# Hybrid encoder layer on eight cores: order of the first loads, two groups of constants, and the place of the context square

## The chip, the cores and the metric

One Trainium2 chip. The same program runs on 8 of its cores at once, each on its own share of the frames and on one running stream; the cores exchange nothing. The metric is device microseconds of the slowest core. A core has TensorE (PE; its weight loads are PEld), VectorE (DVE), ScalarE (ACT), GpSimd (POOL) and SyncE (SP). DMAs are asked for by SP (one queue) and by POOL (another, on which weights are cast from f32 to bf16 on the way); both run on the same 16 DMA engines.

## The reference

One layer of a streaming encoder: RMSNorm, one input projection, stick-breaking attention with 8 heads of 128 beside a short gated convolution, RMSNorm of each, an output projection, and a gated feed-forward network. What matters here is the beginning, in which the keys and values of 4096 context frames are made:

```python
hn = rmsnorm(x, g_norm1)                       # x * rsqrt(mean(x*x) + eps) * g
proj = hn @ w_in
q, k, v, gb, gc, hc = split(proj)
q = rmsnorm(q.reshape(B, T, 8, 128), g_q)
k = rmsnorm(k.reshape(B, T, 8, 128), g_k)
o_attn = stick_breaking_blocks(q, k_all, v_all, P)
u = gc * hc;  o_conv = gb * conv3_causal(u)
x = x + concat(rmsnorm(o_attn), rmsnorm(o_conv)) @ w_out
x = x + (silu(h2 @ w_gate) * (h2 @ w_up)) @ w_down      # h2 = rmsnorm(x)
```

## The kernel before, in words

`build` allocates memory and calls two stages. `stage_front` has two phases: phase A (functions `a_sp`, `a_pool`, `a_pe`, `a_act`, `a_dve`, one for each engine) makes keys, values and queries; the middle phase (`m_...`) does attention and convolution. `stage_rear` does the output projection and the feed-forward network. Each engine runs its own program in order and stops at `wait_ge(semaphore, value)`; nothing but these waits orders the engines among each other.

**Jobs.** Phase A is a list of jobs (lines 147 to 156). Context tile t of 512 frames (t = 0 to 7) has 16 jobs: 8 K jobs, one for each head (16 matmuls of 512 columns, line 535), then 8 V jobs (line 540). Tile 8 is the 64 sample frames. 24 Q jobs follow. After each K job ScalarE squares the keys (`squares`, line 685), TensorE sums the squares over the head with a matmul against ones in the middle of the next job (`key_sums`, line 498), ScalarE makes the factor out of it with a Ln and an Exp (`factor`, lines 692 and 696), and VectorE multiplies (`norm`, lines 800 and 802) and SP stores. After a V job ScalarE copies the values (`values`, line 716, and for the own frames also line 708). The keys have three PSUM buffers, the values two.

**Pieces.** A context tile is made of four pieces of 128 frames, so there are 33 pieces a (the last one is the sample). Each has five events: `sq`, ScalarE squares the whole piece, 128 x 2048 (line 668); `ss`, TensorE sums the squares in 16 small matmuls against ones (`sums`, line 491); `r`, ScalarE makes the factor (lines 673 and 678); `h0` and `h1`, VectorE writes the two halves of the normalized piece (line 779). The table `ev` (lines 178 to 194) hangs each event on a job J of an earlier tile; the events of the first four pieces hang on J = -1, ahead of all jobs:

```python
base, step = tile_start[t] - 16, 4
for i in range(4 if t < 8 else 1):
    a = 4 * t + i
    put(base + step * i - 1, "sq", a)
    put(base + step * i, "ss", a)
```

Within a job TensorE does `ss` ahead of the job's matmuls (line 506); ScalarE does `r`, then `factor` of the job before, then `squares` or `values` of this job, which wait for its last matmul, and `sq` at the end (lines 722 to 736). `sums` waits for the square of its piece (line 487); there is one buffer of squares, so `sq` of a piece also waits for the `sums` of the piece before (line 667).

**Loads.** There are two buffers for pieces. SP loads piece a + 2 (`load_x`, line 286) when it comes to the job of `h1` of piece a and that event is done; in the same loop over jobs it issues the stores of keys and values (`store_k`, `store_v`). Ahead of the loop SP asks for g1T, for pieces 0 and 1, and for 13 more constants (lines 322 to 326). All 14 constants count on one semaphore, `s_c0`, and TensorE (line 500) and VectorE (line 811) wait for all of them before they begin. Phase A itself reads four of them: `onesb`, `g1T`, `gqT`, `gkT`. POOL asks for the eight weight chunks of K (`wk`), two ahead of two memsets and six behind them, and for the V weights (`wv`) in four loads, without any wait between them (lines 369 to 377); then it copies the last block of each tile (line 381) as the tiles are done.

Of the kernel before, what the change touches and what calls it, by code (L numbers as in the profile page):

```python
# [85 lines left out]
def stage_front(nc, d, sb, ps, sem, mix, regf, oacc, cacc, onesb, g2T):  # L86
    with contextlib.ExitStack() as es:
        identb = sb("identb", [128, 128], BF, es); negTb = sb("negTb", [128, 128], BF, es); negUb = sb("negUb", [128, 128], BF, es)
        maskpb = sb("maskpb", [128, 256], BF, es); masksb = sb("masksb", [128, 1024], BF, es)
        g1T = sb("g1Ts", [128, 16], F32, es); gqT = sb("gqTs", [128, 1], F32, es); gkT = sb("gkTs", [128, 1], F32, es)  # L90
# [12 lines left out]
        wk = [regf[:, h * 2048:(h + 1) * 2048].rearrange("p (k n) -> p k n", n=128) for h in range(8)]  # L103
# [76 lines left out]
        def put(J, what, a):  # L180
            ev.setdefault(J, []).append((what, a))
# [4 lines left out]
        for t in range(1, 9):  # L186
            base, step = tile_start[t] - 16, 4
            for i in range(4 if t < 8 else 1):
                a = 4 * t + i
                put(base + step * i - 1, "sq", a)  # L190
                put(base + step * i, "ss", a)
                put(base + step * i, "r", a)
                put(base + step * i + step // 4, "h0", a)
                put(base + step * i + step // 2, "h1", a)

        def cols(a):
            return 128 if a < 32 else 64

        s_c0 = sem("cs"); s_gq = sem("gq"); s_x = [sem("x0"), sem("x1")]; s_wk = [sem(f"wk{i}") for i in range(8)]; s_wv = [sem("wv0"), sem("wv1")]
        s_wq = [sem(f"wq{i}") for i in range(8)]  # L200
        s_xq = sem("xq"); s_ss = sem("ssx"); s_lx = sem("lx"); s_rx = sem("rx"); s_hh = sem("hh"); s_h = sem("hT"); s_hc = sem("hc")
        s_K = sem("K"); s_kq = sem("kq"); s_N = sem("N"); s_ln = sem("lnk"); s_rk = sem("rk"); s_kn = sem("kn")
# [4 lines left out]
        i = 0  # L207
# [4 lines left out]
        i = 0  # L212
# [7 lines left out]
        i = 0  # L220
# [54 lines left out]
        for c in range(24):  # L275
            release += [(s_c, c + 1), (s_u, c + 1), (s_co, c + 1)]

        consts = (("g1T", g1T), ("gqT", gqT), ("gkT", gkT), ("onesb", onesb), ("ident", identb), ("negT", negTb), ("negU", negUb),
                  ("maskp", maskpb), ("masks", masksb), ("gaT", gaT), ("gcT", gcT), ("cwT", cwT), ("scT", scT), ("g2T", g2T))


        def a_sp(sp):
            kd, vd = d["k_keep"], d["v_keep"].rearrange("h p b c -> p h b c")
            vp = d["v_p"].rearrange("(i p m) n -> i m p n", p=64, m=2)

            def load_x(a):
                if a >= 2:
                    sp.wait_ge(s_h, a - 1)
                src = d["x_ctx"][a] if a < 32 else d["x_smp"][:, :, :]
                sp.dma_start(out=xs[a % 2][:, :, :cols(a)], in_=src).then_inc(s_x[a % 2], 16)  # L290

            def store_k(J):
                kind, t, h = jobs[J]
                n = no[J]
                if kind != "K":
                    return
                o = n_own[t, h]
                sp.wait_ge(s_kn, n + 1)
                if t < 8:
                    sp.dma_start(out=kd[h, :, t * 512:(t + 1) * 512], in_=kst[o % 4]).then_inc(s_ks[o % 4], 16)  # L300
                    sp.dma_start(out=d["k_pT"][t, h], in_=kown[o % 4]).then_inc(s_ko[o % 4], 16)
                else:
                    sp.dma_start(out=d["k_sT"][h], in_=kown[o % 4][:, :64]).then_inc(s_ko[o % 4], 16)

            def store_v(J):
                kind, t, a = jobs[J]
                if kind != "V":
                    return
                half, q, m = a
                sp.wait_ge(s_ve, no[J] + 1)  # L310
                if t < 8 and m == 1:
                    v = n_vst[t, half, q]
                    sp.dma_start(out=vd[:, half * 4:(half + 1) * 4, 2 * t + q, :],
                                 in_=vst[v % 4].rearrange("p h m c -> p h (m c)")).then_inc(s_vs[v % 4], 16)
                if (t, a) in v_own:
                    v = v_own[t, a]
                    if t < 8:
                        sp.dma_start(out=vp[t, m, :, half * 512:(half + 1) * 512], in_=v32[v % 2][64:128, :]).then_inc(s_vo[v % 2], 16)
                    else:
                        sp.dma_start(out=d["v_s"][:, half * 512:(half + 1) * 512], in_=v32[v % 2][0:64, :]).then_inc(s_vo[v % 2], 16)  # L320

            sp.dma_start(out=g1T[:], in_=d["g1T"][:, :]).then_inc(s_c0, 16)
            load_x(0)
            load_x(1)
            for nm, t in consts[1:]:
                sp.dma_start(out=t[:], in_=d[nm][:, :]).then_inc(s_c0, 16)
            for J in range(-1, NJ + 2):
                if 0 <= J - 1 < NJ:
                    store_v(J - 1)
                if 0 <= J - 2 < NJ:  # L330
                    store_k(J - 2)
                for what, a in ev.get(J, ()):
                    if what == "h1" and a + 2 < NP:
                        load_x(a + 2)

        def stored(eng, kinds):
            if "k" in kinds:
                for i in range(4):
                    eng.wait_ge(s_ks[i], 16 * 16)
            if "v" in kinds:  # L340
                for i in range(4):
                    eng.wait_ge(s_vs[i], 16 * ((NVS - 1 - i) // 4 + 1))
# [25 lines left out]
        def a_pool(pool):  # L368
            pool.dma_start(out=wk[0], in_=d["w_inc"][8]).then_inc(s_wk[0], 16)
            pool.dma_start(out=wk[1], in_=d["w_inc"][9]).then_inc(s_wk[1], 16)  # L370
            pool.memset(knew[:], 0.0).then_inc(s_z, 1)
            pool.memset(vnew[:], 0.0).then_inc(s_z, 1)
            for h in range(2, 8):
                pool.dma_start(out=wk[h], in_=d["w_inc"][8 + h]).then_inc(s_wk[h], 16)
            for i in range(2):
                for j in range(2):
                    pool.dma_start(out=wv[i][:, j * 8:(j + 1) * 8, :], in_=d["w_v"][i][:, j * 8:(j + 1) * 8, :]).then_inc(s_wv[i], 16)
            for t in range(9):
                if t < 8:
                    pool.wait_ge(s_h, 4 * t + 4)  # L380
                    pool.tensor_copy(out=hown[:, :, t * 130:(t + 1) * 130], in_=hT[t % 2][:, :, 382:512]).then_inc(s_hc, 1)
                else:
                    pool.wait_ge(s_h, 33)
                    pool.tensor_copy(out=hown[:, :, 1040:1104], in_=hT[0][:, :, 0:64]).then_inc(s_hc, 1)
            for h in range(8):
                pool.wait_ge(s_K, no[at["K", 8, h]] + 1)
                pool.dma_start(out=wk[h], in_=d["w_inc"][h]).then_inc(s_wq[h], 16)

        def m_pool(pool):
# [36 lines left out]
            def attn_out(sq):  # L426
# [21 lines left out]
                else:  # L448
# [3 lines left out]
                    pool.wait_ge(s_ps, 2)  # L452
                    pool.tensor_tensor(out=oacc[:, 1024:1088], in0=osq[:, 0:64], in1=osq[:, 64:128], op=ALU.add).then_inc(s_sum, 1)

            pool.wait_ge(s_V, nv)
            for i in range(4):
                load_w(i)
# [26 lines left out]
        def a_pe(pe):  # L484
# [12 lines left out]
                    pe.wait_ge(s_ln, n - 1)  # L497
                pe.matmul(pN[n % 2][:, :w], lhsT=onesb[:, :], rhs=ksq[n % 2][:, :w], start=True, stop=True).then_inc(s_N, 1)

            pe.wait_ge(s_c0, 16 * len(consts))  # L500
            for what, a in ev[-1]:
                if what == "ss":
                    sums(a)
# [1 line left out]
            for J, (kind, t, a) in enumerate(jobs):  # L505
# [15 lines left out]
                if kind == "V":  # L521
                    if n >= 2:
                        pe.wait_ge(s_ve, n - 1)
                    out = pV[n % 2]
                else:
                    if n >= 3:
                        pe.wait_ge(s_kn, n - 2)
                    out = pK[n % 3]
# [26 lines left out]
        def m_pe(pe):  # L555
# [71 lines left out]
            def conv(count):  # L627
                for _ in range(count):
# [15 lines left out]
                    if kk == 15:  # L644
                        ins.then_inc(s_G, 1)

            scores(0)
            for it in range(NU + 3):
                if it + 1 < NU:
# [118 lines left out]
        def a_dve(dve):  # L768
# [39 lines left out]
                    dve.scalar_tensor_tensor(out=knew[:, h, :64], in0=src[:, :64], scalar=gkT[:, :], in1=r[:, :64],  # L808
                                             op0=ALU.mult, op1=ALU.mult).then_inc(s_kn, 1)

            dve.wait_ge(s_c0, 16 * len(consts))
            dve.tensor_scalar(out=gqT[:, :], in0=gqT[:, :], scalar1=float(128.0 ** -0.5), scalar2=None, op0=ALU.mult).then_inc(s_gq, 1)
            dve.wait_ge(s_gq, 1)
            for what, a in ev[-1]:
# [12 lines left out]
        def m_dve(dve):  # L827
# [35 lines left out]
            def conv_gate(c):  # L863
# [11 lines left out]
                else:  # L875
                    dve.tensor_tensor(out=o[:, 0:256].rearrange("p (b t) -> p b t", t=128),
                                      in0=pb[:, 0:260].rearrange("p (b t) -> p b t", t=130)[:, :, 2:130], in1=T, op=ALU.mult)
                    dve.tensor_tensor(out=o[:, 256:320], in0=pb[:, 260:324], in1=t1[:, 256:320], op=ALU.mult).then_inc(s_co, 1)

            dve.wait_ge(s_ve, nv)  # L880
            stored(dve, "v")
            for i in range(2):
                dve.wait_ge(s_vo[i], 16 * ((NVO - 1 - i) // 2 + 1))
            for it in range(NU + 3):
# [19 lines left out]
                if it >= 3 and units[it - 3]['last']:  # L904
                    sq = units[it - 3]['seq']
# [14 lines left out]
        with nc.Block() as blk:  # L920
            @blk.sync
            def _(sp):
                a_sp(sp)
                m_sp(sp)

            @blk.gpsimd
            def _(pool):
                a_pool(pool)
                m_pool(pool)

            @blk.scalar
            def _(act):
                a_act(act)
                m_act(act)

            @blk.vector
            def _(dve):
                a_dve(dve)
                m_dve(dve)

            @blk.tensor
            def _(pe):
                a_pe(pe)
                m_pe(pe)
# [369 lines left out]
```

## Time and profile before

| | us |
|---|---|
| median of three runs | 2549.16 |
| lowest and highest of them | 2500.05 and 2641.01 |
| the profiled execution, whole | 2494.97 |
| its span on the slowest core, first to last instruction | 2493.4 |
| spans of all cores | 2478.3 to 2493.4 |
| PE busy, share of the span | 2156.2, 86% |
| ACT busy | 776.6, 31% |
| DVE busy | 943.8, 38% |
| POOL busy | 313.0, 13% |

The profile is that of one execution on its slowest core. Times in the rows are counted from the first instruction of the span. Matmuls are pipelined, so the busy time of PE isn't PE at its peak. PEclk is the clock that was granted to TensorE, as a share of its full 2.4 GHz; its lower level is 1.2 GHz. In a timeline, the brackets give the idle time of the engine ahead of the instruction and what ended it.

### The profile page before, as it was taken

To read this page: it belongs to the slowest core of one execution; us is meant where nothing else is said; L and a number is where in the kernel's file an instruction comes from. 1 tells how busy PE (TensorE), PEld (TensorE's weight loads), DVE (VectorE), ACT (ScalarE), POOL (GpSimd) and SP (SyncE) were. 2 spreads that over 40 slices of the span, in tenths; PEclk is the share of its full clock that TensorE was granted. 3 is DMA by queue.
4 is the path that set the end of the run, shared out by engine and by line. 5 is a ranking of instruction groups with operands and counts; after the bars stand their busy time and mean duration, and the time that the engine had idled before them with its cause. 6 is when DMAs were issued, how large, how long until landed. Compare 5 with 4: busy or idle time off the path is not lost. (4 is left out here: it accounts for less than half of the span.)

```text
span 2493.4 us, 39055 instructions; the slowest of 8 cores (2478.3 to 2493.4 us)
## 1 busy us (share of the span) xinstructions
PE 2156.2 (86%) x13535; PEld 1255.3 (50%) x13535; DVE 943.8 (38%) x2101; ACT 776.6 (31%) x1383; POOL 313.0 (13%) x407
## 2 busy tenths in 40 slices
PE   0588888888879988888843989999999999999999
PEld 0333333344436554444422555666666666666666
DVE  0433332243202888888842553333333333200000
ACT  0334443344325777777642322111110110000000
POOL 1000000000010233333421341000000000000000
PEclk9999999999989999999965999999999999999999
DMA  9233323333162222222566794334335553155552
GB/s 175 98 93 100 99 79 102 92 90 100 49 117 54 60 69 68 60 61 60 94 111 125 166 207 113 68 72 79 70 68 92 101 98 68 45 124 124 124 124 69
DMA packets 95310, 234.78 MB, mean 94 GB/s; under 512 B 14096, under 2 KB 47376, under 8 KB 88464
## 3 DMA queue, kind: packets, MB, share of 16 engines
q0 software_dynamic: 28224, 119.55, 27.7%
q1 hardware_dynamic: 66896, 112.74, 14.7%
q8 instruction: 113, 1.85, 0.3%
q14 instruction: 77, 0.63, 0.1%
HBM read 308.26 MB, written 43.53 MB: 141 GB/s over the span
## 5 line engine op out<-in xcount | busy, mean ns | idle before, releaser
L1120 PE MATMUL pA<-hb,wg 128*128 128x364 bf16 (+1 forms) x2112 | 346.0, 317 | 0.0
L1132 PE MATMUL pC<-hb,wu 128*128 128x364 bf16 (+1 forms) x2112 | 346.0, 317 | 0.0
L1148 PE MATMUL pSS<-reg,mix 128*128 128x364 bf16 (+1 forms) x2112 | 324.6, 317 | 0.0
L1132 PEld LDWEIGHTS pC<-hb,wu 128*128 128x128 bf16 x2112 | 206.7, 98 | 117.8
L1148 PEld LDWEIGHTS pSS<-reg,mix 128*128 128x128 bf16 x2112 | 206.6, 98 | 117.8
L1120 PEld LDWEIGHTS pA<-hb,wg 128*128 128x128 bf16 x2112 | 206.4, 98 | 118.0
L535 PE MATMUL pS<-mix,reg 128*128 128x512 bf16 (+1 forms) x1152 | 250.2, 372 | 15.3 <-DVE knew L808 15.2
L540 PE MATMUL bk<-reg,mix 128*128 128x512 bf16 (+1 forms) x1056 | 254.4, 404 | 0.0
L1182 ACT ACTIVATE sg<-tg 128x364 f32<-128x364 f32 x132 | 66.8, 507 | 572.0 <-DVE tg L1226 572.0
L642 PE MATMUL bk<-hown,reg 128*128 128x390 bf16 (+1 forms) x1152 | 237.1, 320 | 9.0 <-DVE loc L872 9.0
L491 PE MATMUL bk<-reg,onesbs 128*128 128x128 bf16 (+1 forms) x528 | 43.9, 250 | 174.7 <-ACT reg L668 108.8
L745 ACT ACTIVATE reg<-pS 128x1024 bf16<-128x1024 f32 (+2 forms) x209 | 172.0, 824 | 53.7 <-PE pS L582 47.5
L535 PEld LDWEIGHTS pS<-mix,reg 128*128 128x128 bf16 x1152 | 108.3, 102 | 141.0 <-issue 29.2
L540 PEld LDWEIGHTS bk<-reg,mix 128*128 128x128 bf16 (+1 forms) x1056 | 109.0, 104 | 136.3 <-issue 27.6
L779 DVE SCALAR_TENSOR_TENSOR mix<-reg,g1Ts 128x128 bf16<-128x128 f32 (+1 forms) x528 | 141.5, 344 | 84.9 <-ACT reg L678 84.9
L1226 DVE TENSOR_TENSOR tg<-pA,rb 128x364 f32<-128x364 f32 x132 | 70.7, 536 | 256.2 <-PE pA L1120 249.7
L889 DVE SCALAR_TENSOR_TENSOR reg<-reg 128x512 bf16<-128x512 bf16 (+2 forms) x209 | 124.7, 597 | 76.5 <-ACT reg L745 75.7
L642 PEld LDWEIGHTS bk<-hown,reg 128*128 128x128 bf16 x1152 | 110.1, 98 | 84.9 <-issue 14.4
L800 DVE SCALAR_TENSOR_TENSOR reg<-pS,gkTs,loc 128x128 f32<-128x128 f32 x64 | 22.5, 351 | 328.3 <-ACT loc L696 328.3
L1232 DVE TENSOR_TENSOR su<-pC,rb 128x364 f32<-128x364 f32 x132 | 70.7, 536 | 191.8 <-PE pC L1132 191.8
L902 DVE TENSOR_TENSOR loc<-reg 128x1024 bf16<-128x1024 bf16 (+2 forms) x209 | 138.2, 661 | 11.3 <-ACT reg L753 8.7
L1241 DVE TENSOR_TENSOR hb<-pSS,hb 128x364 f32<-128x364 f32 (+1 forms) x48 | 25.7, 536 | 298.0 <-PE pSS L1148 298.0
(136 smaller groups left out, 2333.9 us busy)
## 6 DMA issues: line engine op xcount, KB each, us to landing
reg<-x_ctx SPq DMA_DIRECT2D x32, 1024.0 KB, 6.1
wg<-w_gatec POOLq DMA_DIRECT2D x44, 512.0 KB, 5.6
wu<-w_upc POOLq DMA_DIRECT2D x44, 512.0 KB, 7.6
mix<-w_downc POOLq DMA_DIRECT2D x16, 1408.0 KB, 12.3
reg<-w_inc POOLq DMA_DIRECT2D x40, 512.0 KB, 9.5
reg<-x_ownT SPq DMA_DIRECT2D x16, 544.0 KB, 6.8
x_keep<-reg SPq DMA_DIRECT2D x16, 544.0 KB, 7.8
hb<-x_keep SPq DMA_DIRECT2D x16, 544.0 KB, 4.4
```

The costliest lines, as they stand in the source:

```text
L535: ins = pe.matmul(out[:, :w_], lhsT=wk[a][:, k, :], rhs=hT[t % 2][:, k, :w_], start=k == 0, stop=k == 15)
L540: ins = pe.matmul(out[:R, :], lhsT=lhs, rhs=wv[half][:, k, :], start=k == 0, stop=k == 15)
L642: ins = pe.matmul(pX[k % 2][:, :n], lhsT=wc[i % 4][:, kk, :], rhs=hown[:, kk, T0:T0 + n], start=kk == 0, stop=kk == 15)
L745: act.activation(out=ef[it % 4][:, 0:3:2, c0:512], in_=pS[it % 2][:, :, c0:512], func=AF.Exp).then_inc(s_E, 1)
L779: ins = dve.scalar_tensor_tensor(out=hT[t % 2][:, k, i * 128:i * 128 + n], in0=xs[a % 2][:, k, :n], scalar=g1T[:, k:k + 1], in1=rbx[a % 2] ...
L889: dve.scalar_tensor_tensor(out=e[:, 1, c0:512], in0=e[:, 0, c0:512], scalar=1.0, in1=e[:, 2, c0:512], op0=ALU.add, op1=ALU.mult).then_inc( ...
L902: dve.tensor_tensor(out=wt[ui % 3][:, :, c0:512], in0=ef[ui % 4][:, 0:2, c0:512], in1=rr[ui % 2][:, c0:512].unsqueeze(1).to_broadcast([128 ...
L1120: ins = pe.matmul(pA[k % 2][:, :n], lhsT=wg[f % 3][:, kc, :], rhs=hb[:, kc, T0:T0 + n], start=kc == 0, stop=kc == 15)
L1132: ins = pe.matmul(pC[k % 2][:, :n], lhsT=wu[f % 3][:, kc, :], rhs=hb[:, kc, T0:T0 + n], start=kc == 0, stop=kc == 15)
L1148: ins = pe.matmul(pS[ct][:, :n], lhsT=wd[mo % 3][:, f, :], rhs=aT[:, f, T0:T0 + n], start=f == 0, stop=f == NF - 1)
L1226: dve.tensor_tensor(out=tg[b][:, :n], in0=pA[b][:, :n], in1=rb[ct][:, :n], op=ALU.mult).then_inc(s_t, 1)
L1232: dve.tensor_tensor(out=su[b][:, :n], in0=pC[b][:, :n], in1=rb[ct][:, :n], op=ALU.mult).then_inc(s_s2, 1)
```

## The change

Pieces: `sq` hangs on job J - 2 of its `ss` instead of J - 1, but on no job ahead of -1. Constants: the four that phase A reads go out behind piece 0 and ahead of piece 1 and count on `s_c0`; the other ten go out when SP comes to job 12 and count on a new semaphore, `s_c1`, for which POOL, TensorE and VectorE wait at the head of the middle phase. Weights: POOL waits for piece 1 ahead of `wk[2]`, for piece 2 ahead of `wk[4]`, and for piece 3 ahead of the V weights.

```diff
-                put(base + step * i - 1, "sq", a)
+                put(max(base + step * i - 2, -1), "sq", a)
...
-        consts = (("g1T", g1T), ("gqT", gqT), ("gkT", gkT), ("onesb", onesb), ("ident", identb), ("negT", negTb), ("negU", negUb),
+        first = (("onesb", onesb), ("gkT", gkT), ("gqT", gqT), ("g1T", g1T))
+        later = (("ident", identb), ("negT", negTb), ("negU", negUb),
                   ("maskp", maskpb), ("masks", masksb), ("gaT", gaT), ("gcT", gcT), ("cwT", cwT), ("scT", scT), ("g2T", g2T))
...
-            sp.dma_start(out=g1T[:], in_=d["g1T"][:, :]).then_inc(s_c0, 16)
             load_x(0)
+            for nm, t in first:
+                sp.dma_start(out=t[:], in_=d[nm][:, :]).then_inc(s_c0, 16)
             load_x(1)
-            for nm, t in consts[1:]:
-                sp.dma_start(out=t[:], in_=d[nm][:, :]).then_inc(s_c0, 16)
             for J in range(-1, NJ + 2):
+                if J == 12:
+                    for nm, t in later:
+                        sp.dma_start(out=t[:], in_=d[nm][:, :]).then_inc(s_c1, 16)
...
             pool.memset(vnew[:], 0.0).then_inc(s_z, 1)
+            pool.wait_ge(s_x[1], 16)
             for h in range(2, 8):
+                if h == 4:
+                    pool.wait_ge(s_x[0], 32)
                 pool.dma_start(out=wk[h], in_=d["w_inc"][8 + h]).then_inc(s_wk[h], 16)
+            pool.wait_ge(s_x[1], 32)
...
-            pe.wait_ge(s_c0, 16 * len(consts))
+            pe.wait_ge(s_c0, 16 * len(first))
...
-            dve.wait_ge(s_c0, 16 * len(consts))
+            dve.wait_ge(s_c0, 16 * len(first))
```

The waits for `s_c1`, `wait_ge(s_c1, 16 * len(later))`, stand ahead of `pool.wait_ge(s_V, nv)` in `m_pool`, of `scores(0)` in `m_pe` and of `dve.wait_ge(s_ve, nv)` in `m_dve`.

## Rows read from the trace of the kernel before

**Rows 1.** Page, part 2: 40 slices of the span, in tenths

```profile
PE   0588888888879988888843989999999999999999
...
PEclk9999999999989999999965999999999999999999
```

**Rows 2.** Waits of TensorE: waiter, releaser, us in total, times, longest us

```profile
PE bk L491 <- ACT reg L668: 108.8, 32, 8.8
PE bk L491 <- DMA g2Ts<-g2T: 65.9, 1, 65.9
```

**Rows 3.** Windows: stretch, its length, busy us of each engine, granted clock, DMA

```profile
97.50:648.00 550.50, 464.17 (x2298) 216.40 (x2296) 174.63 (x560) 218.46 (x336) 13.45 (x7) 0.93 0.31 91
...
648.00:705.00 57.00, 57.00 (x272) 25.89 (x269) 11.20 (x32) 21.07 (x36) 1.04 (x1) 1.00 0.18 53
...
1520.00:2493.00 973.00, 970.49 (x6318) 617.73 (x6316) 226.02 (x444) 70.84 (x140) 51.95 (x98) 1.00 0.42 88
```

**Rows 4.** Line 668 from 97 to 660 us: who waited for it (us, times)

```profile
  PE bk L491: 86.3, 28
```

**Rows 5.** Timeline, a piece behind a K job: start us, us, engine, line [idle before]

```profile
107.64 3.62 PE L535 MATMUL pS<-mix,reg 128*128 128x512 bf16 x16
...
113.35 0.60 ACT L685 ACTIVATE reg<-pS 128x512 bf16<-128x512 f32 x1 [0.35 <-PE pS L535]
...
113.84 1.90 ACT L668 ACTIVATE reg<-reg 128x2048 bf16<-128x2048 f32 x1
...
116.00 1.25 PE L491 MATMUL bk<-reg,onesbs 128*128 128x128 bf16 x16 [2.80 <-ACT reg L668]
...
120.83 0.60 ACT L692 ACTIVATE loc<-bk 128x512 f32<-128x512 f32 x1 [2.74 <-PE bk L498]
```

**Rows 6.** Timeline, a piece behind a V job (same columns)

```profile
612.57 12.25 PE L540 MATMUL bk<-reg,mix 128*128 128x512 bf16 x56
...
625.25 0.59 ACT L708 ACTIVATE loc<-bk 64x512 f32<-64x512 f32 x1 [2.53 <-PE bk L540]
...
626.35 1.90 ACT L668 ACTIVATE reg<-reg 128x2048 bf16<-128x2048 f32 x1
...
628.50 1.71 PE L491 MATMUL bk<-reg,onesbs 128*128 128x128 bf16 x16 [3.69 <-ACT reg L668]
```

**Rows 7.** Line 290, loads of x pieces: the whole run, then 60 to 700 us

```profile
DMA to landing us min/median/max: 4.8/6.1/13.9
...
DMA to landing us min/median/max: 4.8/6.1/7.5
```

**Rows 8.** Timeline of the start (columns as in rows 5)

```profile
1.51 0.89 SPq L290 DMA_DIRECT2D reg<-x_ctx  x2
...
3.87 0.95 SPq L326 DMA_DIRECT2D onesbs<-onesb  x1
...
4.86 0.55 SPq L326 DMA_DIRECT2D identb<-ident  x1
...
9.64 1.91 ACT L668 ACTIVATE reg<-reg 128x2048 bf16<-128x2048 f32 x1
...
65.88 1.86 PE L491 MATMUL bk<-reg,onesbs 128*128 128x128 bf16 x16 [65.88 <-DMA g2Ts<-g2T]
...
73.02 15.69 SPq L290 DMA_DIRECT2D reg<-x_ctx  x3
...
79.04 1.91 ACT L668 ACTIVATE reg<-reg 128x2048 bf16<-128x2048 f32 x1 [5.77 <-DMA reg<-x_ctx]
...
97.52 6.40 PE L535 MATMUL pS<-mix,reg 128*128 128x512 bf16 x24
```

**Rows 9.** DMA, 0 to 70 us: queue's packets, MB, share; issues, KB, us to landing

```profile
q0 software_dynamic: 1728, 8.39, 70.3%
...
onesbs<-onesb SPq DMA_DIRECT2D x1, 32.0 KB, 21.9
identb<-ident SPq DMA_DIRECT2D x1, 32.0 KB, 24.3
```

More of the change, by code:

```diff
@@ L197, in cols @@
             return 128 if a < 32 else 64
-        s_c0 = sem("cs"); s_gq = sem("gq"); s_x = [sem("x0"), sem("x1")]; s_wk = [sem(f"wk{i}") for i in range(8)]; s_wv = [sem("wv0"), sem("wv1")]
+        s_c0 = sem("cs0"); s_c1 = sem("cs1"); s_gq = sem("gq"); s_x = [sem("x0"), sem("x1")]; s_wk = [sem(f"wk{i}") for i in range(8)]; s_wv = [sem("wv0"), sem("wv1")]
         s_wq = [sem(f"wq{i}") for i in range(8)]
@@ L453, in attn_out @@
                     pool.tensor_tensor(out=oacc[:, 1024:1088], in0=osq[:, 0:64], in1=osq[:, 64:128], op=ALU.add).then_inc(s_sum, 1)
+            pool.wait_ge(s_c1, 16 * len(later))
             pool.wait_ge(s_V, nv)
@@ L645, in conv @@
                         ins.then_inc(s_G, 1)
+            pe.wait_ge(s_c1, 16 * len(later))
             scores(0)
@@ L878, in conv_gate @@
                     dve.tensor_tensor(out=o[:, 256:320], in0=pb[:, 260:324], in1=t1[:, 256:320], op=ALU.mult).then_inc(s_co, 1)
+            dve.wait_ge(s_c1, 16 * len(later))
             dve.wait_ge(s_ve, nv)
```

## The prediction

> **What bounds the kernel now.** I read the spans of the cores first: all eight lie within 15.1 us (the table), so one core tells the story of all. The page's 40 slices of 62.3 us come next: TensorE does nothing in the first slice, about eight tenths in slices three to eleven, and nine or more in the rear, with the granted clock in its full tenth nearly everywhere [rows 1]. So the rear half is bound by matmuls and can't move; the front is where time lies idle. The third view is TensorE's waits [rows 2]: line 491, the sums of a context piece's squares, has the two largest, once 65.9 us for the last constant (g2T, which that matmul never reads) and 108.8 us in 32 waits for ScalarE's square of the piece (line 668). The fourth view says what the stage should cost: from 97.5 to 648 us TensorE is busy 464 of 550 us at a granted clock of 0.93, while in the one tile that has no sums (648 to 705) it is busy 57.0 of 57.0 us at 1.00 [rows 3]. The edit touches both waits.
>
> **Part 1, the square moved ahead.** Of the 108.8 us, 86.3 us in 28 waits lie behind 97 us [rows 4]; the other 22.5 us belong to the first pieces and to part 2. (Piece 4's square stood at job -1 and stays there.) The reason for the wait is the order on ScalarE. Its square stands behind the evacuation of job J-1, which needs job J-1's last matmul, and TensorE wants it right after that matmul. On a K job TensorE ends at 113.20, ScalarE squares the keys at 113.35, the piece at 113.84 for 1.90 us, and the sums start at 116.00, 2.80 us late [rows 5]. On a V job it is two copies and then the square: TensorE ends at 624.81, the copies start at 625.25, the square at 626.35, the sums at 628.50, 3.69 us late [rows 6]. One job earlier, the same 2.80 to 3.69 us pass while TensorE runs job J-1. A K job is 16 matmuls in 3.62 us plus a key sum [rows 5], so 0.8 us is spare. A V job is 12.25 / 56 x 16 = 3.50 us [rows 6], so between nothing and 0.24 us stays of each. 14 of the 28 stand behind V jobs: 0 to 3.4 us stay, and I take 1.4 (0.1 each). Gain: 86.3 - 1.4 = 84.9 us.
>
> What else is queued behind the square on ScalarE is the factor of the key job before it, two passes of about 0.60 us [rows 5], and the next squares. The square is done 2.54 us after its job's end (113.20 to 115.74), the factor needs the key sum from the middle of the next job (about 2 us in) and so moves by some 0.5 us, ends near 4.2 us, and the next keys are squared near 4.8 us. Their key sum is due in the middle of job J, at 3.67 + 0.9 + 1.8 = 6.4 us. So nothing is late next: ScalarE has 1.6 us to spare there, VectorE's norm of that job comes 0.5 us later into a triple buffer. If that cover failed, each of the 14 K places would lose what lies over 1.6 us. The square also needs its piece one job sooner. The load is issued behind the h1 of the piece two before, about three jobs (10.5 us) ahead of the new place, and lands in 4.8 to 7.5 us once the start is over [rows 7]; 3 us are spare.
>
> The clock. Over those 550.5 us the granted clock is 0.93, that is, one seventh of the time at 1.2 GHz instead of 2.4; the tile without gaps has 1.00 [rows 3]. Seven tiles take 550.5 / 7 = 78.6 us; less 86.3 / 7 = 12.3 us of waits 66.3; the tile without sums takes 57.0, and four sums at the higher level would be about 0.9 us each: 60.6. What is left, 5.7 us a tile, 40 us in all, is work at the lower level; by the clock alone it is 0.07 x 550.5 = 38.5. Bounds: 0 (the low stretches stay) and 40; I take 38, as the row nearest to the new stage is the tile without gaps.
>
> **Part 2, the first loads.** Now: SP issues both pieces at 1.5 us, ScalarE squares the first at 9.64, but TensorE's first sums start at 65.88, when the last of 14 constants has landed; K job 0 starts at 97.52, 31.6 us later [rows 8]. New: the wait is for four constants that stand right behind piece 0. Floor for the first sums: the square's end, 11.6 us. Ceiling: two small constants asked for one after the other landed at 3.87 + 21.9 = 25.8 and 4.86 + 24.3 = 29.2 us, 3.4 us apart, while weights ran on the other queue [rows 8, 9]; four of them behind piece 0, which is there at 9.64, give 9.6 + 4 x 3.4 = 23.2. Only two weight loads instead of twelve are now beside them, so about half of the four steps is contended: 9.6 + 2 x 3.4 = 16.4 at most half-way, and as piece 0 was there before its square began I take 15.5.
>
> The chain from there is the same 31.6 us, plus what later pieces lose. Piece 1 now stands behind the constants, 3 us. Pieces 2 and 4 each wait for a buffer and are then on the path; alone a piece took 6.0 us (73.02 to the square at 79.04) [rows 8], beside weights at worst 13.9 [rows 7], now that POOL lets weights go in the same gaps: 0 to 8 us each. K job 0 then starts between 15.5 + 31.6 + 3 = 50 and 66; I take 56, as POOL's three waits keep most of the weights behind the piece that is due. Gain: 97.5 - 56 = 41.5 us (31 to 47).
>
> A sentence of the Trainium skill bears on this ("DMA: Bandwidth & Descriptors", Queues, rings and completion order): each engine takes from its queues in turn, packet by packet. By that rule a piece beside weights gets every other turn whatever waits were put in, and the start would be the 66 and the time 2343; the step of 3.4 us between the constants looks like it.
>
> POOL's new waits hold wk2 to wk7 and the V weights; what stands behind them there is only the copy of tile 0's last block, which needs all four pieces anyway. The weights take 70.3% of 70 us = 49 us of all engines [rows 9], six pieces at most 6.1 us each [rows 7]: 86 us at the latest for everything if the queues stay fed, while the first half of the V weights is due at 56 + 8 x 3.67 + 0.9 = 86 and the second 14 us later. Stores of K jobs run beside the tail. I put 0 to 10 us for both and take 3. The ten later constants go out on SP at job 12, behind one V job's stores; at 3.4 us each or less that delays a store whose buffer is wanted four jobs (14 us) later, once: 0 to 10 us, taken as 0. They are needed 600 us later.
>
> **Sum.** 2494.97 us of the profiled execution (span 2493.4 and 1.6 around it) - 84.9 - 38 - 41.5 + 3 = 2333.6, say 2334 us, 6.5% below. That execution is 54 us (2.1%) below the median of the three runs, 2549.16, and 5 us below the lowest; the sum holds against 2494.97, and a median drawn as the old one was could stand as much higher (2388).
>
> **Rivals.**
> 1. The clock doesn't come back. For it: the low stretches recur through the whole stage. Against it: 1.00 in the tile without gaps and in 973 us of the rear at full load [rows 3]. Time: 2334 + 38 = 2372. The Trainium skill has a rule to that effect ("TensorE: Matmul & The Clock Gate", Part 1): a die's clock is held down while three or more of its cores run dense matmuls. The rear here, with eight cores at it, doesn't show it.
> 2. The start stays bound by transfers: the pieces and weights share 16 engines that were full for the first 60 us anyway, so K job 0 comes no sooner than the waits for pieces and V weights allow. Priced with every bound at its bad end: 66, V weights and stores 10, constants 10: 2334 + 10 + 7 + 10 = 2361.
> 3. The square is still in the way at V jobs, where it has no spare time: if the late copies push it by 1.7 us, half the old wait, at 14 places, with half of the clock's gain gone: 2334 + 24 + 19 = 2377.
> 4. Slower: ScalarE, which works in order, now stops for the piece itself. If a piece lands over 11 us after its issue, the square holds the factor and squares behind it and TensorE runs dry on keys. It decides the sign from about 11 + 164 / 28 = 17 us of landing; at 20 us it is 28 x 9 = 252 us, 2334 + 252 = 2586. For it: the 13.9 us at the start. Against it: after the start none of the 31 took over 7.5 [rows 7].
>
> **How the numbers follow.** Forecast 0.77, rival 1 0.08, rival 2 0.07, rival 3 0.04, rival 4 0.02, several at once to about no change 0.02. The low end takes every bound at its good side: 86.3 + 40 + 47, 2322, and 0.5% for the scatter between cores: 2310. The high end takes rivals 1 to 3 in and the offset of a median: 2390. Under a tenth lies above. A difference of 2% is about what can be told from no change here: faster by more than that 0.95 (all but rival 4 and the mixtures), within 0.03, slower 0.02.
>
> **What would show it.** Right: first sums near 15 us, K job 0 near 56; the wait of line 491 for ScalarE down from 108.8 to about 20 us, all at the start; granted clock of the K and V tiles 0.99 or more, each tile about 61 us; the stage behind it unchanged in length. Wrong: sums that wait for x loads or the square at V jobs; key sums (line 498) that wait for ScalarE, which have 1.6 us now; V jobs of tile 0 that wait for weights (line 520); a clock still near 0.93.

## The result, and the profile after

The changed kernel takes 2338.45 us (median of four runs) where 2334 were forecast; the ratio to the kernel before is 0.9318, 95% interval 0.9245 to 0.9392. Run again beside experiments on another chip it took 2330.85 us, ratio 0.9346 (0.9333 to 0.9358). Runs in which the cores of one die had a lower granted clock and took longer are left out of the ratios, so one experiment below, the one group of constants, stands with two runs and no interval.

In the profiled execution (2337.52 us, span 2335.7) the 40 slices of the page now show work from the first slice on, and TensorE busy in 90% or more of slices two to nine [rows 1]:

```profile
PE   1999999996988888887449899999999999999999
...
PEclk9999999997999999998569999999999999999999
```

TensorE's waits (waiter, releaser, us in total, times, longest us) are for a square of ScalarE's and for a constant, as in [rows 2], but of other sizes:

```profile
PE bk L499 <- ACT reg L677: 34.7, 4, 17.5
...
PE bk L499 <- DMA g1Ts<-g1T: 16.4, 1, 16.4
```

Lines have moved on by eight or nine, so 499 is 491 and 677 is 668. The wait for the last constant that counts, g2T before and g1T now, went from 65.9 us to 16.4. Of 32 waits for the square four are left, all ahead of K job 0; the 28 behind it, 86.3 us [rows 4], are gone to the last one. The windows of the tiles with sums, of the tile without, and of the rear (stretch, length, busy us of each engine, granted clock, DMA):

```profile
60.00:485.00 425.00, 425.00 (x2279) 204.10 (x2277) 174.65 (x560) 213.61 (x334) 13.47 (x7) 1.00 0.46 126
485.00:542.00 57.00, 57.00 (x280) 26.09 (x279) 11.20 (x32) 22.57 (x39) 1.04 (x1) 1.00 0.20 56
...
1362.00:2335.00 973.00, 970.80 (x6320) 617.92 (x6318) 225.84 (x444) 70.53 (x139) 51.93 (x98) 1.00 0.42 87
```

Against [rows 3] the first line is the news: TensorE is busy in all of 425 us at a granted clock of 1.00, where it was busy 464 of 550 at 0.93. The other two are as before.

How the square is hidden is seen in the timeline at a V job (start us, us, engine, line; a bracket tells idle time), to be held against [rows 6]:

```profile
103.75 0.59 ACT L717 ACTIVATE loc<-bk 64x512 f32<-64x512 f32 x1 [2.86 <-PE bk L548]
...
104.85 1.90 ACT L677 ACTIVATE reg<-reg 128x2048 bf16<-128x2048 f32 x1
...
107.00 1.05 PE L499 MATMUL bk<-reg,onesbs 128*128 128x128 bf16 x16
107.20 0.59 ACT L717 ACTIVATE loc<-bk 64x512 f32<-64x512 f32 x1 [0.45 <-PE bk L548]
```

The square ends at 106.75 and the sums start at 107.00 with no idle time ahead of them; ScalarE is idle for 0.45 us before the next copies. So at V jobs the cover just reaches, by 0.25 us. At a K job, to be held against [rows 5], it reaches by 1 us, from 136.22 to 137.18:

```profile
134.32 1.90 ACT L677 ACTIVATE reg<-reg 128x2048 bf16<-128x2048 f32 x1
...
137.18 1.06 PE L499 MATMUL bk<-reg,onesbs 128*128 128x128 bf16 x16
...
137.49 0.60 ACT L694 ACTIVATE reg<-pS 128x512 bf16<-128x512 f32 x1
...
139.80 0.38 PE L506 MATMUL bk<-reg,onesbs 128*128 128x512 bf16 x1
```

The start, the same view, against [rows 8]:

```profile
1.51 0.42 SPq L325 DMA_DIRECT2D onesbs<-onesb  x1
...
9.46 1.91 ACT L677 ACTIVATE reg<-reg 128x2048 bf16<-128x2048 f32 x1
...
16.41 1.87 PE L499 MATMUL bk<-reg,onesbs 128*128 128x128 bf16 x16 [16.41 <-DMA g1Ts<-g1T]
...
32.27 1.91 ACT L677 ACTIVATE reg<-reg 128x2048 bf16<-128x2048 f32 x1 [8.47 <-DMA reg<-x_ctx]
...
56.42 1.91 ACT L677 ACTIVATE reg<-reg 128x2048 bf16<-128x2048 f32 x1 [14.54 <-DMA reg<-x_ctx]
...
60.24 7.09 PE L543 MATMUL pS<-mix,reg 128*128 128x512 bf16 x24
```

The first sums start 49.5 us earlier, K job 0 only 37.3. In between ScalarE waits 8.5 us for piece 2 and 14.5 us for piece 4.

The spans add up as follows. Start (to K job 0): 97.52 to 60.24, 37.3 us less. Front (K job 0 to the first K job of tile 7, at 648.05 before and at 486.90 now): 550.5 to 426.7, 123.9 us less, of which 86.3 are the waits and the other 37.6 matmuls that run faster, the clock. The rest: 1845.4 to 1848.8, 3.5 us more. Together 157.7 us, the difference of the spans 2493.4 and 2335.7. Each of them is that of its slowest core; on the mean of the eight cores the rest takes 1840.4 us before and 1839.3 now, so the 3.5 us are the spread between cores and not the change.

### The profile page after: what moved, and what is told of

The parts are those of the page before. It is cut to its first block and busy times, and to the rows that moved or that the text cites. A ratio compares the mean times of both kernels' runs of the same rounds, so it can differ in the third digit from the quotient of the medians.

```text
span 2335.7 us, 39061 instructions; the slowest of 8 cores (2311.1 to 2335.7 us)
## 1 busy us (share of the span) xinstructions
PE 2120.7 (91%) x13535; PEld 1245.4 (53%) x13535; DVE 944.4 (40%) x2101; ACT 772.7 (33%) x1383; POOL 313.6 (13%) x407
## 5 line engine op out<-in xcount | busy, mean ns | idle before, releaser
L543 PE MATMUL pS<-mix,reg 128*128 128x512 bf16 (+1 forms) x1152 | 241.5, 363 | 16.2 <-DVE knew L817 16.1
L548 PE MATMUL bk<-reg,mix 128*128 128x512 bf16 (+1 forms) x1056 | 233.1, 380 | 0.0
L548 PEld LDWEIGHTS bk<-reg,mix 128*128 128x128 bf16 (+1 forms) x1056 | 103.2, 98 | 121.4 <-issue 1.2
L762 ACT ACTIVATE reg<-bk 128x512 bf16<-128x512 f32 (+2 forms) x209 | 104.5, 500 | 97.9 <-PE bk L599 88.7
```

The source lines that it names most:

```text
L543: ins = pe.matmul(out[:, :w_], lhsT=wk[a][:, k, :], rhs=hT[t % 2][:, k, :w_], start=k == 0, stop=k == 15)
L548: ins = pe.matmul(out[:R, :], lhsT=lhs, rhs=wv[half][:, k, :], start=k == 0, stop=k == 15)
L762: act.activation(out=rr[ui % 2][:, c0:512], in_=pR[:, c0:512], func=AF.Exp).then_inc(s_R, 1)
```

## The experiments

All edits are against the changed kernel unless said otherwise.

**The square alone.** The kernel before with one line.

```diff
-                put(base + step * i - 1, "sq", a)
+                put(max(base + step * i - 2, -1), "sq", a)
```

> The kernel before with one edit: the square of each piece one job ahead; loads and constants as before. If the two parts add up, it takes 125 us off (86 of waits, 38 of clock): 2495 - 125 = 2370 us, the first sums still at 66 us, the front from K job 0 to the last piece's sums about 427 us instead of 550. If the square needed the earlier start to be of use, the gain would be under 100 us, 2395 or more.

Measured 2370.51 us, ratio 0.9503 (0.9489 to 0.9516). The window of the front:

```profile
97.50:523.00 425.50, 425.50 (x2292) 204.41 (x2290) 174.62 (x560) 214.04 (x334) 13.46 (x7) 1.00 0.39 117
```

The old start at 97.5 us, then the same 425 us without a gap at full clock as in the changed kernel. This part is worth 124 us by itself and needs nothing of the other.

**The loads alone.**

```diff
-                put(max(base + step * i - 2, -1), "sq", a)
+                put(base + step * i - 1, "sq", a)
```

> The changed kernel with the square back at the job before its sums; loads, constants and POOL's waits as changed. If the parts add up, only the start moves, 37 us: 2495 - 37 = 2458 us, with 28 waits of line 499 behind the start, 86 us, and a granted clock of 0.93 in the tiles. If the clock's return came from the loads and not from the gaps, the clock would be 1.00 and the time about 2420.

Measured 2455.04 us, ratio 0.9838 (0.9822 to 0.9853). The window of its front and its waits (the second line from the view of the waits):

```profile
62.00:610.00 548.00, 459.45 (x2237) 215.30 (x2277) 174.58 (x560) 216.48 (x334) 13.45 (x7) 0.93 0.34 98
...
PE bk L499 <- ACT reg L677: 121.2, 32, 16.8
```

Of the 121.2 us, 34.6 are the four waits of the start and 86.6 the 28 behind it. With the new loads and the old gaps the clock is at 0.93 again: the loads have no part in it. On this chip the kernel before took 2494.95 us, so the parts are worth 124.4 and 39.9 us, 164.3 together; beside the second run of the changed kernel, on another chip, the whole was worth 2493.98 - 2330.85 = 163.1. They add.

**Half of the gaps back.** The square at J - 1 for the pieces whose sums stand behind a V job.

```diff
-                put(max(base + step * i - 2, -1), "sq", a)
+                put(max(base + step * i - (1 if i in (0, 3) else 2), -1), "sq", a)
```

> The changed kernel with the square back at J - 1 for the 14 pieces whose sums stand behind a V job, and at J - 2 for the other 14. 14 waits of 3.4 us come back: 47 us. If gaps pull the clock down, about half of the low stretches come back too, 18 us: 2338 + 65 = 2403 us, granted clock near 0.96 in the tiles. If the clock needs all 28 gaps, or comes from something else, 2385 and a clock of 1.00.

Measured 2397.68 us, ratio 0.9602 (0.9587 to 0.9618), 59 to 67 us above the changed kernel's two results. Its waits and its front:

```profile
PE bk L499 <- ACT reg L677: 81.6, 18, 15.7
...
60.00:540.00 480.00, 432.37 (x2201) 207.90 (x2242) 174.61 (x560) 212.49 (x330) 12.82 (x7) 0.96 0.41 112
```

Of the 81.6 us, 34.5 are the four waits of the start, 47 the 14 that were put back; 0.04 x 480 = 19 us are the clock, worked out from the window. So half of the gaps bring half of the loss of clock. With the two runs above this shows that the lower level came from the gaps. Where it sits is seen in the kernel before, right behind the gap of [rows 5]: eight matmuls take 3.41 us, where sixteen of the same shape took 3.62 at 107.64.

```profile
117.05 3.41 PE L535 MATMUL pS<-mix,reg 128*128 128x512 bf16 x8
```

**Three and four jobs ahead.** `- 3` and `- 4` in the same line.

> The changed kernel with the square at J - 3. If one job ahead already hides all of it, nothing is left to gain: 2338 us within 5, no waits of line 499 behind the start. Rival 4 in small: the piece is wanted one job (3.5 us) sooner and had 3 us to spare by the prediction, less as it now lands in 7.6 us instead of 6.1; then ScalarE waits for pieces, 0 to 1.5 us each, and TensorE loses up to 20 us: 2345 to 2358.

> The changed kernel with the square at J - 4. At J - 3 nothing was gained or lost, so a cover of one job is enough; at J - 4 the piece is wanted about 3.5 us before it can be there, by the prediction's count of jobs and the 7.5 us of a load. If rival 4 is a real mechanism, ScalarE now waits for pieces at the K places (about 1 to 4 us each, 14 to 21 places), keys are squared late, and TensorE loses 10 to 60 us: 2348 to 2398. If ScalarE's slack swallows it, 2338 within 5.

Three ahead: 2331.77 us, ratio 0.9335 (0.9320 to 0.9349), no wait of line 499 behind the start and 0.7 us of ScalarE for a piece, once. Four ahead: 2335.05 us, ratio 0.9355 (0.9341 to 0.9370), beside 0.9346 (0.9333 to 0.9358) of the changed kernel on that chip, so no difference that these runs can tell. What ScalarE and TensorE wait for from 60 to 500 us in it:

```profile
ACT reg L677 <- DMA reg<-x_ctx: 11.8, 13, 4.8
...
PE bk L506 <- ACT reg L694: 5.2, 2, 4.0
```

Here is rival 4 as a mechanism: ScalarE stops for the piece, 13 times. But the price is 5.2 us of TensorE in two places; ScalarE's spare time takes the rest. The 10 to 60 us that were expected of it didn't come.

**Without POOL's waits.** The three `pool.wait_ge(s_x[...])` lines taken out.

> The changed kernel without POOL's three waits: all twelve weight loads go out at once. If engines take from both queues in turn and the waits keep weights behind the pieces, constants and pieces 1, 2 and 4 come later, K job 0 at 64 to 70 us instead of 60, the time 4 to 10 us longer. If only the total of bytes binds (rival 2), K job 0 stays at 60 us within 2 and the time is unchanged; if the waits leave engines idle, it is shorter.

**One group of constants.** The ten later constants right behind piece 1, and both engines wait for them at the start; POOL's waits stay.

```diff
             load_x(1)
+            for nm, t in later:
+                sp.dma_start(out=t[:], in_=d[nm][:, :]).then_inc(s_c1, 16)
             for J in range(-1, NJ + 2):
-                if J == 12:
-                    for nm, t in later:
-                        sp.dma_start(out=t[:], in_=d[nm][:, :]).then_inc(s_c1, 16)
...
             pe.wait_ge(s_c0, 16 * len(first))
+            pe.wait_ge(s_c1, 16 * len(later))
...
             dve.wait_ge(s_c0, 16 * len(first))
+            dve.wait_ge(s_c1, 16 * len(later))
```

> The changed kernel with the ten later constants sent behind piece 1 and waited for by TensorE and VectorE at the start again; POOL's waits stay. If the group is what counts, the first sums wait for 14 constants and piece 1, some 10 steps of 1 to 3.4 us behind 19 us: 30 to 50 us instead of 16.4, K job 0 at 70 to 85, the time 12 to 27 us longer. If POOL's waits are what counts, the constants run nearly alone and the first sums start at 22 us or less, the time within 5 us of 2338.

Without POOL's waits: 2341.11 us, ratio 0.9382 (0.9368 to 0.9395), 3 to 10 us above the changed kernel's two results, which weren't taken beside it. One group: 2335.2 us in both runs. The first sums and K job 0 in the timelines, without POOL's waits:

```profile
20.56 1.86 PE L495 MATMUL bk<-reg,onesbs 128*128 128x128 bf16 x16 [20.56 <-DMA g1Ts<-g1T]
...
67.49 6.51 PE L539 MATMUL pS<-mix,reg 128*128 128x512 bf16 x23 [0.22 <-issue]
```

and with one group:

```profile
21.73 1.87 PE L498 MATMUL bk<-reg,onesbs 128*128 128x128 bf16 x16 [21.73 <-DMA g2Ts<-g2T]
...
60.21 6.64 PE L543 MATMUL pS<-mix,reg 128*128 128x512 bf16 x24
```

Both start their sums later than the changed kernel, by 4 and by 5 us. With the weights held back K job 0 comes at 60.21 all the same; without that at 67.5. So the group of four constants is worth nothing once POOL waits, and, with the new order of loads, 30 us (97.5 to 67.5) if it doesn't; POOL's waits, with the new order of loads, are worth 37 us alone. The new order is in both runs, so its own share isn't known. The two edits cure one thing, weights that go out ahead of all else, and together they bring 37 us and not 67.

**What holds piece 4.** First the V weights behind piece 4 instead of piece 3:

```diff
-            pool.wait_ge(s_x[1], 32)
+            pool.wait_ge(s_x[0], 48)
```

> The changed kernel with the V weights held until piece 4 has landed, instead of piece 3. Piece 4 landed 14.5 us after its issue in the changed kernel, beside V weights. If it was they that held it, it lands in 8 to 10 us, K job 0 at 54 to 56 instead of 60, no V job waits for weights, and the time is 5 us shorter. If it was the K weights, which are still ahead of it, K job 0 stays at 59 to 60.

Then four K chunks in two pairs, the second pair behind piece 4 with the V weights, and the constants ahead of piece 0:

```diff
+            for nm, t in first:
+                sp.dma_start(out=t[:], in_=d[nm][:, :]).then_inc(s_c0, 16)
             load_x(0)
-            for nm, t in first:
-                sp.dma_start(out=t[:], in_=d[nm][:, :]).then_inc(s_c0, 16)
...
+                if h == 6:
+                    pool.wait_ge(s_x[0], 48)
...
-            pool.wait_ge(s_x[1], 32)
```

> The four constants ahead of piece 0; wk2 and wk3 behind piece 1, wk4 and wk5 behind piece 2, wk6, wk7 and the V weights behind piece 4. With the V weights alone behind piece 4 it still landed 11.5 us after its issue, so the K weights hold it. If they do, it now lands in 6 to 8 us, K job 0 starts at 50 to 54, and the time is 6 to 10 us below that of the changed kernel, unless a V job of tile 0 then waits for its weights (line 520 and 528), which would give back 0 to 8 us.

V weights behind piece 4: 2330.39 us, ratio 0.9342 (0.9329 to 0.9356). Its square of piece 4, and K job 0:

```profile
54.81 1.91 ACT L677 ACTIVATE reg<-reg 128x2048 bf16<-128x2048 f32 x1 [11.53 <-DMA reg<-x_ctx]
...
59.05 6.56 PE L543 MATMUL pS<-mix,reg 128*128 128x512 bf16 x23 [0.22 <-issue]
```

Both expectations of the cause were half right: with the V weights away ScalarE still waits 11.5 us instead of 14.5, and K job 0 comes 1 us sooner. With the second pair of K weights behind the piece as well the wait is 6.3 us and K job 0 starts at 53.40, so they hold it too (the version after this one has the constants back in place and a wait of 5.4). The 6 to 10 us that were expected of it didn't come (2334.97 us, ratio 0.9346, 0.9331 to 0.9360), as this is new:

```profile
49.58 1.91 ACT L678 ACTIVATE reg<-reg 128x2048 bf16<-128x2048 f32 x1 [6.26 <-DMA reg<-x_ctx]
...
90.46 1.91 ACT L678 ACTIVATE reg<-reg 128x2048 bf16<-128x2048 f32 x1 [8.20 <-DMA reg<-x_ctx]
...
92.62 1.86 PE L500 MATMUL bk<-reg,onesbs 128*128 128x128 bf16 x16 [5.47 <-ACT reg L678]
```

Piece 6, asked for at 68.91 in the midst of the V weights and behind the stores of K jobs, is there at 90 us only, and TensorE waits 5.5 us for its square. Whether weights or stores held it, this run alone doesn't tell; the next one moves half of the V weights.

**Weights by need.** From that the last version: the constants as in the changed kernel, wk6, wk7 and half of the V weights behind piece 4, the other half behind piece 6.

```diff
                 if h == 4:
                     pool.wait_ge(s_x[0], 32)
+                if h == 6:
+                    pool.wait_ge(s_x[0], 48)
...
-            pool.wait_ge(s_x[1], 32)
             for i in range(2):
+                if i == 1:
+                    pool.wait_ge(s_x[0], 64)
```

> The changed kernel with wk6, wk7 and the first half of the V weights behind piece 4 and the second half behind piece 6. Piece 4 then lands in 6 to 8 us and K job 0 starts at 50 to 52 us instead of 60; piece 6 meets only the first half of the V weights, so the wait of 5 to 9 us that the run with everything behind piece 4 had is gone, unless the second half now comes late for its V jobs (0 to 5 us). Time 5 to 9 us below the changed kernel's on this chip; if pieces and weights only share a full set of engines, within 3.

> The changed kernel as it is, on the chip of the two others, for comparison: 2338 us within 6.

Measured 2323.40 us, ratio 0.9319 (0.9306 to 0.9331), beside 2330.85 us and 0.9346 (0.9333 to 0.9358) of the changed kernel on the same chip: 7.5 us less, and the intervals just don't meet. (The changed kernel, expected at 2338 within 6, came out 1 us below that.) Piece 4, K job 0, and what is still late:

```profile
48.92 1.91 ACT L680 ACTIVATE reg<-reg 128x2048 bf16<-128x2048 f32 x1 [5.37 <-DMA reg<-x_ctx]
...
53.17 5.74 PE L546 MATMUL pS<-mix,reg 128*128 128x512 bf16 x23 [0.22 <-issue]
...
101.10 1.05 PE L502 MATMUL bk<-reg,onesbs 128*128 128x128 bf16 x16 [2.41 <-ACT reg L680]
```

This is the fastest version of the study. It moves K job 0 another 7 us forward and, on this core, pays 2.4 us for piece 7, which nobody had expected. Against the changed kernel's profile on the same chip the first K job of tile 7 comes 3.3 us sooner on the slowest core and 6.7 us on the mean of the eight (485.9 to 479.2), and what is behind it takes as long (1834.3 and 1834.5 on the mean): the gain lies where the edit is.

## Why the prediction came out, and the step that didn't

**The square.** Forecast 84.9 us of waits, measured 86.3. The mechanism held: two to four microseconds of ScalarE's work stood between a job's end and the sums, and one job covers them. The 1.4 us kept back for V jobs weren't needed, as 107.00 in the timeline shows. (By the prediction's own rows at most 3.69 - 3.50 = 0.19 us of each could have stayed, not 0.24.) ScalarE's spare time ahead of the next key sum, 1.6 us by the forecast, is 1.7 (138.09 to 139.80 in the timeline of the K job). Nothing else became late: no line of TensorE's waits from 60 to 500 us names ScalarE or a piece. The count of jobs for the load was a little pessimistic; three ahead is still free.

**The clock.** Forecast 38 us, measured 37.6, and tied to the gaps by three runs: none 1.00, half of them 0.96, all of them 0.93. Rival 1 is out: in the windows from 62 to 482 us all eight cores are busy in at least 417 of 420 us, and each was granted 1.00. So the rule of the Trainium skill that stood with it ("TensorE: Matmul & The Clock Gate", Part 1) doesn't show in this profile.

**The start.** Forecast 41.5 us, measured 37.3, inside the bounds of 31 to 47; but the step behind it failed. The sum took the first sums (15.5 forecast, 16.4 measured), the old chain of 31.6 us, and 9 us that later pieces lose: 3 for piece 1 and 6 for pieces 2 and 4. They lost 12.2: piece 1 nothing, piece 2 2.7 (ScalarE's wait of 8.47 us against 5.77), piece 4 9.5 (14.54 against 5.03 at the same place before), more than the 8 us that were its bound. So the loss of piece 4 was mis-sized, and that the total of the start came out within its bounds is in part luck. The sentence that it rested on, "POOL's three waits keep most of the weights behind the piece that is due", holds for pieces 1 and 3, less for piece 2, which met the two K weights that piece 1 had let go, and not for piece 4, which met the K weights that piece 2 had let go and the V weights that piece 3 had let go, and took 56.42 - 41.59 = 14.8 us from issue to square. Held back, as in the last version, it took 5.7. The first sums don't set K job 0 either: with one group of constants they came 5.3 us later and K job 0 stayed. What sets it is the landing of piece 4. So the transfers bind the start, as rival 2 said, though 6 us short of its price. The rule of the Trainium skill on queues that take turns ("DMA: Bandwidth & Descriptors", Queues, rings and completion order) was taken to give 66 us whatever waits were put in. Without the waits it was 67.5, with them 60, and with better ones 53: the waits decide how often a piece meets weights. Whether the engines then take turns packet by packet no run here shows.

**The 3 us** for weights and stores were an allowance for the first tile; TensorE has no wait there. (The working behind it took 6.1 us as the most a piece takes, which [rows 7] have as the median; nothing hung on it.) The rest of the kernel is 3.5 us longer in the profile, which is the spread between cores, as said above. So the profiled execution, 2337.5 beside 2333.6, is near for several reasons at once: 4.2 us too much for the start, 3.5 of spread and 0.4 of the clock against 3 that weren't needed and 1.4 more of the waits.

## What to carry to other kernels

Where an in-order engine makes something for another at the end of its own step, count what stands between the step's start and the hand-over, and move it ahead by as many steps as cover it, one here. In this kernel a gap cost its own length and some 40% again in clock (19 us on 47, 37.6 on 86.3). First loads are a question of what must land by when: hold back what is needed later, and check every piece up to the first job, not the first wait. Two edits that cure the same crowding aren't to be added up: here 30 and 37 us made 37.

## What had not been expected

Tiny constants are not cheap beside weights. With the four constants ahead of piece 0 (the second version above), onesb landed in 1.9 us, but the 8 KB of g1T took 11.5 us, and piece 0 was there at 16.7 us, where the changed kernel has it at 8.2; the view of the DMAs in the first 20 us:

```profile
onesbs<-onesb SPq DMA_DIRECT2D x1, 32.0 KB, 1.9
gkTs<-gkT SPq DMA_DIRECT2D x1, 0.5 KB, 2.5
gqTs<-gqT SPq DMA_DIRECT2D x1, 0.5 KB, 7.4
g1Ts<-g1T SPq DMA_DIRECT2D x1, 8.0 KB, 11.5
```

In the kernel before, where g1T was asked for ahead of everything, it took 1.6 us. The first weights began in between; which of the two, the weights or the many small packets, costs more wasn't tried apart.

In the profiled core a piece lands in 7.6 us (median, 60 us on) instead of 6.1 [rows 7]; nobody waits for it. The denser front isn't shown to be the cause: over the eight cores the medians are 5.7 to 7.6 against 5.5 to 6.3 before, and 5.6 to 6.0 in the last version, whose front is as dense.
